# Selecting 256 keys through the complement of the sure ones: three VectorE and four GpSimd operations per tile

### Which function is being tuned?

```python
score = jnp.einsum('bth,bths->bts', wi.astype(jnp.float32), idx)
score = jnp.where(admiss[None], score, NEG)
_, sel = lax.top_k(score, topk)          # topk = 256
...
logits = jnp.where(valid[:, :, None, None, :], logits + bias, NEG)
p = jax.nn.softmax(logits, axis=-1).astype(v.dtype)
```

### What does the change do?

VectorE now marks the keys that are not sure (score at most the upper limit), gets the number still needed from that count, marks the candidates with a multiplication in place of a subtraction, and does the running count: three background parts per tile in place of six. The last four operations of a tile (comparison with the number needed, product with the candidates, difference from the not-sure mask, scaling by 1e30) are issued on GpSimd, inside its loop over attention A's tiles: tile 2 before GpSimd's multiplication of A's tile 5, tiles 3 and 4 before tile 6, 5 and 6 before tile 7, 7 and 8 before tile 8. Three buffers rotate in place of two, and VectorE waits for GpSimd where it takes one again: the first part of tile t waits for tile t-2, the second part for tile t-1. The last background step is 93, in attention A.

```diff
--- before.py
+++ after.py
@@ -638,7 +638,12 @@
 
 def background_step(x):
 
-    return ("bisect", x // 3, x % 3) if x <= 3 * BISECTIONS else ("select", 2 + (x - 3 * BISECTIONS - 1) // 6, (x - 3 * BISECTIONS - 1) % 6)
+    return ("bisect", x // 3, x % 3) if x <= 3 * BISECTIONS else ("select", 2 + (x - 3 * BISECTIONS - 1) // 3, (x - 3 * BISECTIONS - 1) % 3)
+
+
+def select_buffers(t):
+
+    return [SCR[0], SCR[1], COUNT_JUNK][2 * t % 3], [SCR[0], SCR[1], COUNT_JUNK][(2 * t + 1) % 3]
 
 
 def searcher(nc, dve, T, ctx):
@@ -683,22 +688,20 @@
 
 
         r, w = rows_of(t), width_b(t)
-        x, sure, cand = T(score_at(t), w, r), T(SCR[0], w, r), T(SCR[1], w, r)
-        need = T(R_NEED, 1, r)
+        open_at, cand_at = select_buffers(t)
+        x, not_sure, cand = T(score_at(t), w, r), T(open_at, w, r), T(cand_at, w, r)
+        need = T(R_NEED + t, 1, r)
         if part == 0:
-            link(nc.vector.tensor_scalar(sure, x, T(R_HI + t - 2, 1, r), 0.0, ALU.is_gt, ALU.add, accum_out=T(R_NSURE, 1, r)))
+            if t >= 4:
+                dve.wait_ge(ctx.selected, 4 * (t - 3))
+            link(nc.vector.tensor_scalar(not_sure, x, T(R_HI + t - 2, 1, r), 0.0, ALU.is_le, ALU.add, accum_out=T(R_NSURE, 1, r)))
+            link(nc.vector.tensor_scalar(need, T(R_NSURE, 1, r), 1.0, float(TOPK - w), ALU.mult, ALU.add))
         elif part == 1:
-            nc.vector.tensor_scalar(need, T(R_NSURE, 1, r), -1.0, float(TOPK), ALU.mult, ALU.add).then_inc(bis, 1)
-            links[0] += 1
-            link(nc.vector.scalar_tensor_tensor(cand, x, T(R_LO + t - 2, 1, r), sure, ALU.is_ge, ALU.subtract))
+            if t >= 3:
+                dve.wait_ge(ctx.selected, 4 * (t - 2))
+            link(nc.vector.scalar_tensor_tensor(cand, x, T(R_LO + t - 2, 1, r), not_sure, ALU.is_ge, ALU.mult))
         elif part == 2:
-            link(nc.vector.tensor_tensor_scan(x, cand, cand, 0.0, ALU.add, ALU.max))
-        elif part == 3:
-            link(nc.vector.scalar_tensor_tensor(cand, x, need, cand, ALU.is_le, ALU.mult))
-        elif part == 4:
-            link(nc.vector.tensor_tensor(sure, sure, cand, ALU.add))
-        elif part == 5:
-            link(nc.vector.tensor_scalar(x, sure, -BIG, BIG, ALU.mult, ALU.add))
+            nc.vector.tensor_tensor_scan(x, cand, cand, 0.0, ALU.add, ALU.max).then_inc(ctx.scanned, 1)
 
     def step(x):
         kind, i, part = background_step(x)
@@ -729,6 +732,7 @@
     ki_in, aux_turned, aux_read = sem("ki_in"), sem("aux_turned"), sem("aux_read")
     idx_mm, relu_done, acc_done, limits = sem("idx_mm"), sem("relu_done"), sem("acc_done"), sem("limits")
     ctx.bis, ctx.mid_ready, ctx.counted = sem("bis"), sem("mid_ready"), sem("counted")
+    ctx.scanned, ctx.selected = sem("scanned"), sem("selected")
     ctx.links = [0]
     w_in = ins["w_in"][0].rearrange("(t p) n -> p t n", p=P)
     ki_raw = score_at(SAMPLE)
@@ -912,6 +916,7 @@
 PAIRS = [(t, c) for t in range(NT) for c in range(HEADS // 2)]
 RT = 864
 AUX_AT = 8
+SELECT_AFTER = ((), (), (), (), (), (2,), (3, 4), (5, 6), (7, 8))
 KB_RAW = BIAS_A + 2 * NTOK
 
 
@@ -958,7 +963,7 @@
     NBUF = len(pbuf)
     q_at = QA if band else QB
     x0 = ctx.searched
-    LAST_X = 3 * BISECTIONS + 6 * (NT - 2)
+    LAST_X = 3 * BISECTIONS + 3 * (NT - 2)
     d_r = d_rinv[0 if band else 1]
 
 
@@ -1062,7 +1067,24 @@
                     nc.gpsimd.memset(T3(BIAS_A, HEADS, 640)[0:64, lo:hi, 576:640], BIG).then_inc(edge_done, 1)
                     pool.wait_ge(edge_done, 3 + 2 * i)
                     nc.gpsimd.memset(T3(BIAS_A, HEADS, 640)[64:128, lo:hi, 0:64], BIG).then_inc(edge_done, 1)
+            def finish_selection(t):
+
+
+                r, w = rows_of(t), width_b(t)
+                open_at, cand_at = select_buffers(t)
+                x, not_sure, cand = T(score_at(t), w, r), T(open_at, w, r), T(cand_at, w, r)
+                pool.wait_ge(ctx.scanned, t - 1)
+                nc.gpsimd.tensor_scalar(x, x, T(R_NEED + t, 1, r), None, ALU.is_le).then_inc(ctx.selected, 1)
+                pool.wait_ge(ctx.selected, 4 * t - 7)
+                nc.gpsimd.tensor_tensor(cand, x, cand, ALU.mult).then_inc(ctx.selected, 1)
+                pool.wait_ge(ctx.selected, 4 * t - 6)
+                nc.gpsimd.tensor_tensor(x, not_sure, cand, ALU.subtract).then_inc(ctx.selected, 1)
+                pool.wait_ge(ctx.selected, 4 * t - 5)
+                nc.gpsimd.tensor_scalar(x, x, BIG, None, ALU.mult).then_inc(ctx.selected, 1)
+
             for t in range(NT):
+                for t2 in (SELECT_AFTER[t] if band else ()):
+                    finish_selection(t2)
                 r = rows_of(t)
                 pool.wait_ge(rinv_in, 32 * t + 32)
                 pool.wait_ge(o_read, t + 1)
@@ -1244,6 +1266,8 @@
                             other = T(BIAS_A + 640 * h + (0 if t == SAMPLE else first_key(t) - (P * t - WIN)), w, r)
                         else:
                             dve.wait_ge(part, ready)
+                            if t >= 2:
+                                dve.wait_ge(ctx.selected, 4 * (t - 1))
                             other = T(R_M01 + P * (1 - t), w) if t < 2 else T(score_at(t), main, r)
                         nm = T(R_NM + u % 16, 1, r)
                         if main == w:
```

### What does the profiler show before the change?

The page is one execution under the profiler, slowest core; times in us unless marked ns, Lnnn a source line. Parts: engine busy times, 40 slices in busy tenths (PEclk is TensorE's granted clock), DMA queues, the critical chain, the costliest instruction groups (busy, mean ns, idle before and its releaser), DMA issues. The chain is left out here.

```text
span 1745.4 us, 23998 instructions
## 1 busy us (share of the span) xinstructions
PE 1550.6 (89%) x9370; PEld 1295.4 (74%) x9370; DVE 762.3 (44%) x1533; ACT 634.1 (36%) x1254; POOL 124.1 (7%) x124
## 2 busy tenths in 40 slices
PE   2699797889689868996897999999999999999997
PEld 0476685488645545655685999999999998887876
DVE  2411247677677788652454111111111113455454
ACT  3210234466677546763444111111111112453433
POOL 2131000000000000000122000000000001011020
PEclk9899899899879969995998999999999999999999
DMA  9377310011300120002422111111111112643442
GB/s 307 140 265 235 86 31 19 19 37 42 118 29 19 40 45 20 18 10 86 142 87 83 42 48 43 41 48 48 48 41 43 48 48 91 240 133 127 153 145 97
DMA packets 116325, 146.80 MB, mean 84 GB/s; under 512 B 15617, under 2 KB 91729, under 8 KB 114161
## 3 DMA queue, kind: packets, MB, share of 16 engines
q1 hardware_dynamic: 114384, 140.70, 25.0%
q0 software_dynamic: 1856, 4.98, 1.0%
HBM read 128.61 MB, written 19.02 MB: 85 GB/s over the span
## 5 line engine op out<-in xcount | busy, mean ns | idle before, releaser
L1587 PE MATMUL ps<-h_hi,w_hi 128*128 128x352 f32 x1056 | 340.8, 323 | 4.7 <-DVE w_lo L1627 4.7
L1587 PE MATMUL ps<-h_lo,w_hi 128*128 128x352 f32 x1056 | 341.7, 324 | 0.0
L1587 PE MATMUL ps<-h_hi,w_lo 128*128 128x352 f32 x1056 | 341.5, 323 | 0.0
L1587 PEld LDWEIGHTS ps<-h_hi,w_hi 128*128 128x128 f32 x1056 | 199.2, 189 | 4.8 <-DVE w_lo L1627 4.8
L1587 PEld LDWEIGHTS ps<-h_hi,w_lo 128*128 128x128 f32 x1056 | 199.1, 189 | 0.0
L1587 PEld LDWEIGHTS ps<-h_lo,w_hi 128*128 128x128 f32 x1056 | 199.1, 189 | 0.0
L894 PE MATMUL ps<-h_hi,wb_hi 128*128 128x352 f32 x384 | 130.2, 339 | 34.7 <-ACT queries L809 10.4
L1627 DVE TENSOR_TENSOR w_lo<-raw_weights,w_hi 128x1024 fp32r<-128x1024 f32 x44 | 53.7, 1223 | 235.7 <-ACT w_hi L1601 235.7
L1725 PE MATMUL ps<-w_hi,a_hi 128*128 128x512 f32 x352 | 137.7, 391 | 3.9 <-DVE a_lo L1537 3.7
L1725 PE MATMUL ps<-w_lo,a_hi 128*128 128x512 f32 x352 | 137.0, 389 | 0.0
L1725 PE MATMUL ps<-w_hi,a_lo 128*128 128x512 f32 x352 | 137.0, 389 | 0.0
(11 more groups left out here) (221 smaller groups left out, 2654.7 us busy)
## 6 DMA issues: line engine op xcount, KB each, us to landing
front_work<-in_w_ada SPq DMA_DIRECT2D x24, 1024.0 KB, 7.2
raw_more<-in_w_down SPq DMA_DIRECT2D x34, 512.0 KB, 3.3
raw_weights<-in_w_down SPq DMA_DIRECT2D x32, 512.0 KB, 3.2
raw_weights<-in_w_gate SPq DMA_DIRECT2D x22, 512.0 KB, 3.8
raw_weights<-in_w_up SPq DMA_DIRECT2D x22, 512.0 KB, 3.8
w_raw<-in_w_in SPq DMA_DIRECT2D x32, 256.0 KB, 2.9
values_keys<-in_x_prompt SPq DMA_DIRECT2D x4, 1024.0 KB, 17.1
attention_work<-scratch_rinv SPq DMA_DIRECT2D x32, 128.0 KB, 3.0
```

The source lines that it names most:

```text
L1587: mm = nc.tensor.matmul(B(3 * i + c, CH), cut[i][a][:, P * k:P * k + P], h[:, NTOK * k + CH * c:NTOK * k + CH * (c + 1)], start=(k == 0 an ...
```

### How fast was the old version?

| | |
|---|---|
| median of 3 runs | 1745.4 us (1741.53 to 1749.22) |
| profiled execution, its own time | 1747.29 us |
| its span | 1745.4 us |
| TensorE matmul busy | 1550.6 us (89%) |
| VectorE busy | 762.3 us (44%) |
| ScalarE busy | 634.1 us (36%) |
| GpSimd busy | 124.1 us (7%) |

### What was expected?

Attention A's end was taken to be bound by the VectorE-GpSimd chain, early B by VectorE's selection holding up TensorE. A grows some 25 us, B gives back about 12, net about 13 slower: 1758 us, 8 in 10 between 1747 and 1773.

### Did it help?

Slower: a run takes 1.8% more time than it did.

With the change the kernel takes 1776.24 us (median of 4 runs, 1772.14 to 1778.63) against 1744.88 us before: the ratio is 1.0176, 95% interval 1.0157 to 1.0196, so it is 31 us slower. The profiled execution is the fastest of the four (1772.14 us); its span is 1770.4 us, 25.0 us longer than the span of before.

The account below looks back on a forecast made before the run.

Parts of the forecast that it names:

- B starts for all engines together, right after A's last work: End of attention A: TensorE restarts at 633.45, when the last VectorE step of A is done; no separate size.
- The selection of tiles 6, 7 and 8 becomes a chain of scan, four GpSimd operations, candidates, next scan, about 35 us long: End of attention A: from tile 6's scan near 624 to 659 instead of 633; A grows by some 25 us.
- B gives back about 12 us, the time in which TensorE stands idle early in B: Early attention B, 60 us concerned: emptying VectorE's background steps 95 to 114 wins about TensorE's idle time, about 12 us.
- The way to the other side, GpSimd at 4 ns per column and B 17 us shorter: Attention A grows by only 10 us, B gives back 17: 1738 us; faster by over 0.5% had chance 0.06.

### Why was the prediction right about the side and wrong about the size?

The forecast was 1758 us, 13 us slower, with a range up to 1773. It came out at 1776.24, 31 us slower.

The main cause of the measured outcome is that attention A cannot end before the last three tiles' selection does. VectorE and GpSimd take turns on tiles 6, 7 and 8 in a stretch where no other engine has work: A's tail grew from 14.6 to 49.5 us. With the operations of those three tiles put into attention B, and nothing else changed, the tail was 12.2 us and the kernel took 1741.92 us, 0.9979 of before. With the closing operations put back on VectorE, but everything still in A, it took 1761.46 us: GpSimd makes about half of the loss, and the gathering in A the other half.

- *B starts for all engines together, right after A's last work.* Right: GpSimd's last operation of A ended at 663.44 us, TensorE's first of B began at 663.79.
- *The selection of tiles 6, 7 and 8 becomes a chain of scan, four GpSimd operations, candidates, next scan, about 35 us long.* Right in form, too small: it took 42.2 us. The term that was mis-sized is the GpSimd operations, taken as 8.4 ns per column. At 1024 columns they took 2.85, 2.34, 2.34 and 2.77 us, together 10.1 ns per column, and for the three tiles with the gaps between them 30.8 us, against 25.0. The two-tensor ones cost 2.3 ns per column, within the 1.9 to 3.1 that were read from the trace before. The one-tensor ones had no row, and were put at 1.7 ns, below all that was measured; they took 2.7 to 2.8, more than the two-tensor ones. The other 1.2 us are mainly tile 7's candidates on VectorE, 2.39 us in place of 1.3.
- *B gives back about 12 us, the time in which TensorE stands idle early in B.* This step failed. It took all of that idle time as the price of VectorE's selection. B gave 6.5 us. With the selection in B left out of the old kernel, and A unchanged, it also gave only 6.3 (185.0 to 178.8). In the 60 us that the forecast meant, TensorE was idle 11.6 us before and is idle 5.3 us after: the other half of its waits is for VectorE's own operations of attention B, which the change leaves there. In B's first 66.6 us TensorE waited 14.6 us for them before, when they stood in one queue with the selection, and 7.5 us after. What the clock adds to this the runs leave open: TensorE is at half clock for the first 18 to 26 us of B, with TensorE kept busy at full clock up to 0.5 us before B as well (there B took 177.8 us), and up to the end of B's tile 3 the traces without selection in B differ by 2.5 us, the later the longer the half clock lasts.
- *The way to the other side, GpSimd at 4 ns per column and B 17 us shorter.* Neither came: 10.1 ns and 6.5 us.

Put together from the two profiled executions: A is 31.2 us longer where 25 was forecast, B 6.5 us shorter where 12 was forecast, and the rest 0.3 us longer, which makes the 25.0 us between their spans. The chain being 7 us longer than forecast was softened by its start, at 621.26 us where 624 was taken. The difference of the medians is 31.4 us, since the profiled execution of after lies 4.1 us under its median and that of before 2.4 us above. That of before had A's steps up to tile 7 at 153.4 us, where the other traces have 149.7 or 149.8 unless VectorE closes tiles there; whether that is why it was long is not shown. In the steps of A ahead of the tail GpSimd's help held: they take 149.7 us with GpSimd closing tiles 2 to 5 and 157.9 us with VectorE closing them. Against the old kernel nothing was won there, as its steps take 149.7 us too in the run without selection in B.

### What carries over to other kernels?

Work that rides in the background of a stage must end while the stage still has work of its own; what is left at a stage's end is paid in full by every engine, and a slower engine in that chain makes it longer still: the closing operations of the last three tiles took 30.8 us on GpSimd and 9.8 us on VectorE. Before moving work from one stage into an earlier one, lay its last pieces on the earlier stage's last steps and count what runs beside them. And the idle time of the engine that bounds a stage is only an upper limit for what a freed neighbour gives back: a run that leaves the neighbour's work out shows the true figure.

### What did the hardware show that was not expected?

- On GpSimd an operation on one tensor was dearer than one on two: at 128x1024, comparison with a number per partition 2.85 us, scaling by a constant 2.77 us, product and difference of two tensors 2.34 us each. On VectorE the same scaling took 0.69 us; at 128x896 the difference took 2.07 us on GpSimd and 1.09 us on VectorE. The Trainium skill, "GPSIMD Engine Reference", section "4.1 Engine selection", puts two-input elementwise work at about twice VectorE's time and one-input work at roughly line rate. Here the two-input ratio was 1.9, which agrees; the one-input ratio was 4.0, and one input cost more than two, so the second half does not hold for these operations.
- VectorE's candidates took 2.39 us for tile 7, where GpSimd's product with the reciprocals began 0.05 us later (632.82, 1.26 us), and 1.17 us in the run without GpSimd's closings, where no such product ran beside them. Tile 5's candidates show the same: 2.13 us where the product began 0.05 us later (605.46, 1.28 us), and 1.00 us without it. Both times the difference is about the length of the product, as if the one had waited for the other. The candidates never ran beside GpSimd's closing operations, for which they wait, so nothing is known of those. That the two wait for each other was not tested.
- The granted clock of TensorE fell from 1.00 to 0.50 some 2.5 us into B although TensorE had been busy until 0.5 us before B, and with or without a long idle time it stood at full speed again only from about 18 to 26 us into B.
